# The wait for stored tables moved to the next norm, and the first two attention units moved around the fourth query tile

## What was changed

The wait of VectorE for the stores of the tables in buffers 2 and 3 moves from ahead of the first `f_half` of `second_norm` to ahead of its `norm_half(0, ...)`. `scores(0)` moves from behind the fourth query tile to ahead of it, `scores(1)` to its middle, behind `rope_pair`; `soften(0)` and `soften(1)` move ahead of VectorE's rotation of the third and fourth tile, and `exps(0)` and `exps(1)` ahead of ScalarE's copies of the fourth. The functions themselves are unchanged.

```diff
@@ -754,26 +754,6 @@
             last = value_blocks(h)
         last.then_inc(tile_done, 1)
         g.after(2)
-        starts("qproj")
-        for t, banks in enumerate(((6, 7), (0, 1), (2, 3), (6, 7))):
-            u = g.n % 2
-            g.after()
-            pe.wait_ge(w_split, g.parts(1))
-            if t == 1:
-                pe.wait_ge(sem("v_copied"), 1)
-            elif t:
-                pe.wait_ge(sem("qraw"), 2 * (t - 1))
-            for m in range(2):
-                if m:
-                    pe.wait_ge(w_split, g.parts())
-                for k in range(DC):
-                    if t == m == 0:
-                        pe.wait_ge(h_ready, H_AT["q"] + k + 1)
-                    last = products(bank(banks[m]), u * TILE + (m * DC + k) * P, chunk(h_hi, k), chunk(h_lo, k), k == 0, k == DC - 1)
-                if m == 0:
-                    rope_pair()
-            last.then_inc(tile_done, 1)
-
         def scores(j):
 
             n, gkv = UNIT[j]
@@ -797,6 +777,30 @@
                                         kdup[p0:p0 + 64, k0 + lo:k0 + 256], start=False, stop=(hh >= 2))
             last.then_inc(sem("s_done"), 1)
 
+        starts("qproj")
+        for t, banks in enumerate(((6, 7), (0, 1), (2, 3), (6, 7))):
+            u = g.n % 2
+            g.after()
+            pe.wait_ge(w_split, g.parts(1))
+            if t == 1:
+                pe.wait_ge(sem("v_copied"), 1)
+            elif t:
+                pe.wait_ge(sem("qraw"), 2 * (t - 1))
+            if t == 3:
+                scores(0)
+            for m in range(2):
+                if m:
+                    pe.wait_ge(w_split, g.parts())
+                for k in range(DC):
+                    if t == m == 0:
+                        pe.wait_ge(h_ready, H_AT["q"] + k + 1)
+                    last = products(bank(banks[m]), u * TILE + (m * DC + k) * P, chunk(h_hi, k), chunk(h_lo, k), k == 0, k == DC - 1)
+                if m == 0:
+                    rope_pair()
+                    if t == 3:
+                        scores(1)
+            last.then_inc(tile_done, 1)
+
         def turned(j):
 
             pe.wait_ge(sem("p_ready"), j + 1)
@@ -845,8 +849,6 @@
             if m:
                 last.then_inc(tile_done if t < 2 else sem("oproj_half"), 1)
 
-        scores(0)
-        scores(1)
         rope_pair()
         for j in range(UNITS):
             turned(j)
@@ -1473,8 +1475,25 @@
         act.wait_ge(sem("plane_zero"), 1)
         nc.scalar.activation(unit_r[:, :], ident[:, :], ACT.Copy)
         nc.scalar.activation(band_r[:, :], masks[:, 256:512], ACT.Copy).then_inc(sem("band_set"), 1)
+        def exps(j):
+
+            b, lo = (j % 2) * 24, 0 if UNIT[j][0] else P
+            act.wait_ge(sem("nm_ready"), j + 1)
+            if j >= 2:
+                act.wait_ge(sem("pt_psum"), j - 1)
+            elif j == 0:
+                act.wait_ge(sem("plane_re"), 1)
+            for hh in range(4):
+                o = (j % 2) * 1024 + hh * 256 + lo
+                nc.scalar.activation(s_sb[:, o:o + 256 - lo], bank(2 * (j % 2) + hh // 2, 256 - lo, off=256 * (hh % 2) + lo), ACT.Exp, scale=0.125,
+                                     bias=mx[:, b + 4 + hh:b + 5 + hh], accum_out=mx[:, b + 12 + hh:b + 13 + hh])
+            nc.scalar.activation(mx[:, b + 16:b + 20], mx[:, b + 8:b + 12], ACT.Exp).then_inc(sem("exp_done"), 1)
+
         C["qraw"].n = 1
         for t, banks in enumerate(((6, 7), (0, 1), (2, 3), (6, 7))):
+            if t == 3:
+                exps(0)
+                exps(1)
             act.wait_ge(tile_done, tile_at(g.n))
             for m in range(2):
                 act.wait_ge(rope_done, C["qraw"].now())
@@ -1493,20 +1512,6 @@
                     ins.then_inc(sem("k_copied"), 1)
             g.after()
 
-        def exps(j):
-
-            b, lo = (j % 2) * 24, 0 if UNIT[j][0] else P
-            act.wait_ge(sem("nm_ready"), j + 1)
-            if j >= 2:
-                act.wait_ge(sem("pt_psum"), j - 1)
-            elif j == 0:
-                act.wait_ge(sem("plane_re"), 1)
-            for hh in range(4):
-                o = (j % 2) * 1024 + hh * 256 + lo
-                nc.scalar.activation(s_sb[:, o:o + 256 - lo], bank(2 * (j % 2) + hh // 2, 256 - lo, off=256 * (hh % 2) + lo), ACT.Exp, scale=0.125,
-                                     bias=mx[:, b + 4 + hh:b + 5 + hh], accum_out=mx[:, b + 12 + hh:b + 13 + hh])
-            nc.scalar.activation(mx[:, b + 16:b + 20], mx[:, b + 8:b + 12], ACT.Exp).then_inc(sem("exp_done"), 1)
-
         def copy_weights(j):
 
             n, gkv = UNIT[j]
@@ -1538,8 +1543,6 @@
             act.wait_ge(tile_done, tile_at(g.n + 2 + i))
             take(LATE[i], 1, LATE_BANKS[i])
 
-        exps(0)
-        exps(1)
         for j in range(UNITS):
             copy_weights(j)
             output_hi(j)
@@ -1966,7 +1969,7 @@
                     dve.wait_ge(dve_step, steps[i - 1])
                     nc.vector.tensor_tensor(xc, xc, halved(f, chunks[i - 1], h), ADD).then_inc(x_ready, 1)
 
-        def second_norm(f_half, post, gains, dst_hi, dst_lo, shift=None):
+        def second_norm(f_half, post, gains, dst_hi, dst_lo, shift=None, stored=()):
 
             f_half(0, 0)
             f_half(1, 0)
@@ -1984,6 +1987,8 @@
             rstd_of(0)
             post_halves(1, (2,), post)
             rstd_on_all()
+            for s in stored:
+                dve.wait_ge(s, 32)
             norm_half(0, gains, dst_hi, dst_lo, shift)
             split_lo()
             post_halves(1, (3, 4, 5, 6, 7), post)
@@ -2356,10 +2361,6 @@
                         turns5(0)
                         turns5(1)
                     tiles(f"ffn{layer}_out_b", add_out, (out_chunk, 1), splits="last", then=more_turns5 if layer else constants5, last=2)
-            if layer:
-                for k in (2, 3):
-                    dve.wait_ge(sem(f"tab_stored{k}"), 32)
-
             def add_half(t, h):
                 free, u = evacuated(t, h)
                 d = halved(f, 6 + t, h)
@@ -2367,7 +2368,7 @@
 
             post = lambda c: v("ffn_post", 8 * layer + c)
             if layer:
-                second_norm(add_half, post, lambda c: gain[:, c:c + 1], h_hi, h_lo, lambda c: mod[:, c:c + 1])
+                second_norm(add_half, post, lambda c: gain[:, c:c + 1], h_hi, h_lo, lambda c: mod[:, c:c + 1], (sem("tab_stored2"), sem("tab_stored3")))
             else:
                 second_norm(add_half, post, lambda c: v("kv_norm", c), a_hi, a_lo)
 
@@ -2395,12 +2396,6 @@
         g.after()
         dve.wait_ge(sem("b_landed"), 16)
         early5(0)
-        for t in range(4):
-            if t < 2:
-                split_lo()
-            rope(g.n % 2)
-            g.after()
-
         def soften(j):
 
             n, gkv = UNIT[j]
@@ -2424,6 +2419,16 @@
             one = ident[:, :].rearrange("p (o k) -> p o k", o=1).broadcast_to([P, 4, P])
             nc.vector.tensor_tensor(as3(rec_diag[:, :], 4), one, rec, MUL).then_inc(sem("p_ready"), 1)
 
+        for t in range(4):
+            if t < 2:
+                split_lo()
+            if t == 2:
+                soften(0)
+            if t == 3:
+                soften(1)
+            rope(g.n % 2)
+            g.after()
+
         def output_lo(j):
 
             n, gkv = UNIT[j]
@@ -2432,8 +2437,6 @@
             nc.vector.tensor_tensor(as3(h_lo[:, :], DC)[dst], as3(bank(7, 256), 2), as3(h_hi[:, :], DC)[dst].bitcast(f32),
                                     SUB).then_inc(sem("o_split"), 1)
 
-        soften(0)
-        soften(1)
         weigh(0)
         dve.wait_ge(sem("c_landed"), 16)
         for j in range(UNITS):
```

## What the kernel has to compute

```python
q = rope(h @ w_q, cos, sin)                       # 16 heads of 64, 4 key heads
s = einsum('bnqhgd,bnkhd->bnhgqk', q / 8, kk)     # 4 blocks of 128 queries, 256 keys each
s = where(valid, s, NEG_INF)
m = maximum(max(s, axis=-1), sink)
p = exp(s - m)
denom = sum(p, axis=-1) + exp(sink - m)
o = einsum('bnhgqk,bnkhd->bnhgqd', p, vv) / denom
...
x = x + rms_norm(conv_glu_ffn(rms_norm(x, g1), ...), g2)   # second feed-forward
...
h = modulate(rms_norm(x, g3), shift, scale)       # input of the S5 layer, whose
                                                  # scan uses tables of cos and sin
```

## Where the time went without the edit

| | |
|---|---|
| time, median of 3 runs | 2452.32 us (2451.9 to 2454.26) |
| the profiled execution: its time, its span | 2454.99 us, 2453.0 us |
| TensorE matmul busy | 2330.9 us (95%) |
| VectorE busy | 1490.4 us (61%) |
| ScalarE busy | 1097.0 us (45%) |
| GpSimd busy | 392.5 us (16%) |
| share of the chain that ended last | PE 82%, DVE 11%, ACT 3%, issue 2%, POOL 1%, DMA 1% |
| from 480 to 600 us: PE busy, granted clock | 102.01 of 120 us, 0.94 |
| from 1050 to 1110 us: PE busy, granted clock | 42.88 of 60 us, 0.83 |

### One profiled run, no edit

The page is one execution under the profiler, slowest core; times in us unless marked ns, Lnnn a source line. Parts: engine busy times, 40 slices in busy tenths (PEclk is TensorE's granted clock), DMA queues, the critical chain, the costliest instruction groups (busy, mean ns, idle before and its releaser), DMA issues.

```text
span 2453.0 us, 34935 instructions
## 1 busy us (share of the span) xinstructions
PE 2330.9 (95%) x12834; PEld 1961.3 (80%) x12834; DVE 1490.4 (61%) x2213; ACT 1097.0 (45%) x1768; POOL 392.5 (16%) x408
## 2 busy tenths in 40 slices
PE   8999999788889999979898999999999999999998
PEld 7788888666788788777688888888877778888887
DVE  5785788857578858868745423426767753542433
ACT  5653553445555443644344412325457862431331
POOL 0120122322322212230010000010014421000001
PEclk9999999899999999989999999999999999999999
DMA  5345453122235455434222222222221212222222
GB/s 205 137 174 194 177 184 111 69 69 87 89 118 200 168 167 187 166 131 178 92 88 84 102 86 103 87 93 89 98 78 37 70 53 88 103 88 100 103 86 69
DMA packets 56348, 282.51 MB, mean 115 GB/s; under 512 B 7996, under 2 KB 19008, under 8 KB 28336
## 3 DMA queue, kind: packets, MB, share of 16 engines
q1 hardware_dynamic: 34144, 213.85, 24.3%
q0 software_dynamic: 12560, 58.80, 6.8%
q10 hardware_dynamic: 9536, 8.39, 1.0%
HBM read 265.15 MB, written 15.86 MB: 115 GB/s over the span
## 4 chain that ended last, share of the span: by engine, by line
PE 82%; DVE 11%; ACT 3%; issue 2%; POOL 1%; DMA 1%; SPq 0%; DVEq 0%; ACTq 0%; POOLq 0%
PE ps L481 23%; PE ps L482 23%; PE ps L483 23%; DVE w_lo L1876 3%; PE ps L1031 1%; PE ps L1033 1%; PE ps L1032 1%; PE ps L1071 1%; DVE tg L1941 1%; POOL sqsum L2829 1%; ACT w_hi L1145 1%; PE ps L810 1%; PE ps L1087 1%; DVE x L1967 1%; PE ps L999 1%
## 5 line engine op out<-in xcount | busy, mean ns | idle before, releaser
L481 PE MATMUL ps<-h_hi,w_hi 128*128 128x512 f32 (+1 forms) x2016 | 742.1, 368 | 26.5 <-DVE w_lo L1876 12.0
L1876 DVE TENSOR_TENSOR w_lo<-raw,w_hi 128x1024 fp32r<-128x1024 f32 x386 | 508.8, 1360 | 405.1 <-ACT w_hi L1145 404.7
L482 PE MATMUL ps<-h_lo,w_hi 128*128 128x512 f32 (+1 forms) x2016 | 731.6, 363 | 0.0
L483 PE MATMUL ps<-h_hi,w_lo 128*128 128x512 f32 (+1 forms) x2016 | 731.3, 363 | 0.0
L1145 ACT ACTIVATE w_hi<-raw 128x1024 fp32r<-128x1024 f32 x386 | 386.8, 1052 | 417.8 <-PE ps L483 416.1
L481 PEld LDWEIGHTS ps<-h_hi,w_hi 128*128 128x128 f32 x2016 | 387.1, 192 | 92.8 <-issue 15.3
L481 PE MATMUL ps<-a_hi,w_hi 128*128 128x512 f32 (+1 forms) x1164 | 424.5, 365 | 14.0 <-DVE w_lo L1876 3.6
L482 PEld LDWEIGHTS ps<-h_lo,w_hi 128*128 128x128 f32 x2016 | 387.6, 192 | 57.6 <-issue 1.0
L483 PEld LDWEIGHTS ps<-h_hi,w_lo 128*128 128x128 f32 x2016 | 387.2, 192 | 57.2
L482 PE MATMUL ps<-a_lo,w_hi 128*128 128x512 f32 (+1 forms) x1164 | 422.0, 363 | 0.0
L483 PE MATMUL ps<-a_hi,w_lo 128*128 128x512 f32 (+1 forms) x1164 | 421.8, 362 | 0.0
(11 more groups left out here) (395 smaller groups left out, 2631.2 us busy)
## 6 DMA issues: line engine op xcount, KB each, us to landing
raw<-weights_dram SPq DMA_DIRECT2D x161, 1024.0 KB, 4.8
ada_w<-ada_dram POOLq DMA_DIRECT2D x48, 1024.0 KB, 5.1
raw<-weights_dram SPq DMA_DIRECT2D x32, 704.0 KB, 3.9
par<-par_dram SPq DMA_DIRECT2D x8, 1152.0 KB, 7.3
par_dram<-plane POOLq DMA_DIRECT2D x10, 512.0 KB, 3.8
tab<-tab_dram SPq DMA_DIRECT2D x8, 512.0 KB, 5.5
x_tok<-x_rows_dram SPq DMA_DIRECT2D x4, 512.0 KB, 6.2
x<-x_in_dram SPq DMA_DIRECT2D x1, 2048.0 KB, 14.4
```

Of the source, the lines that this page charges most:

```text
L481: nc.tensor.matmul(dst, w_hi[:, o:o + P], rhs_hi, start=start, stop=False)
L482: nc.tensor.matmul(dst, w_hi[:, o:o + P], rhs_lo, start=False, stop=False)
L483: return nc.tensor.matmul(dst, w_lo[:, o:o + P], rhs_hi, start=False, stop=last)
L1876: nc.vector.tensor_tensor(w_lo[:, o], raw[:, o], w_hi[:, o].bitcast(f32), SUB).then_inc(w_split, 1)
```

## Timing with the edit

The edit hardly moved the run time (-0.31%).

The kernel with the change takes 2445.75 us (median of 12 runs, 2443.11 to 2448.14); the kernel before took 2452.74 us in the same series (median of 12). The ratio is 0.9969, with a 95% interval of 0.9962 to 0.9977: faster by 0.31%, some 7.6 us by the ratio, against 8.0 forecast. A second series gave 0.9970 (0.9960 to 0.9980).

A forecast was written before the change was run, and what follows sets the result against it. The prediction took TensorE (95% busy) to bound the kernel, idling behind VectorE in both places. It summed 5.2 + 2.8 = 8.0 us off 2452.3 us to 2444.3 us, between 2441.0 and 2448.0.

The forecast's parts named there:

- The wait: End of second feed-forward: moving VectorE's 6.03 us wait for the table store gains 3.7 + 1.5 = 5.2 us.
- the norm behind would shift whole: End of second feed-forward: the norm chain behind the adds moves earlier as a whole with the 5.2 us.
- The expected clock part: End of second feed-forward: after its idle time TensorE runs slow, 0.41 us a matmul against 0.28, costing another 1.5 us.
- The attention: Start of attention: units 0 and 1 made during the fourth query tile, net gain 2.8 us.
- 0.7 us for the rotation that now waits for a copy: Fourth query tile: rotation matmuls must wait for the first copy out of the banks, a loss of about 0.7 us.
- 0.5 us for changes between kinds of matmul: Fourth query tile: three changes between matmul kinds, with the scores now inside the tile, cost some 0.5 us.
- the first term: Start of attention: maxima for units 0 and 1, with exponentials following, leave the path to the first diagonal, gaining 4.2 us.
- The way to the other side: Fourth tile: maxima and exponentials delay rotation or copies, TensorE stalls 5 us per unit, norm wait ends elsewhere: 2457.5 us; slower: 0.02.

## Review

### Why the prediction was right, and where not

**The measured outcome and its main cause.** The kernel became faster by 0.31% (ratio 0.9969, 0.9962 to 0.9977), from 2452.74 to 2445.75 us. The main cause is the wait of VectorE for the stored tables, moved from the front of the second feed-forward's last adds to the next norm. With that alone, the kernel gained 5.6 us (ratio 0.9977, 0.9966 to 0.9988); with the attention's new order alone, 2.7 us (0.9989, 0.9980 to 0.9998).

**The wait: right, in mechanism and size.** The prediction said that VectorE's 6.03 us in front of its first add held TensorE idle for 3.6 us and let its clock fall for another 1.5 us, that the adds do not touch the tables, and that the norm behind would shift whole: 5.2 us. The stretch around the norm (from the last pair of weight splits, VectorE's operations that write `w_lo`, ahead of the second feed-forward's norm to the first pair in it) went from 28.6 us to 23.3 us, 5.3 us shorter, and it was 23.3 us too with the moved wait alone. The expected clock part was there: before, the matmuls behind the idle time took 0.41 us, after the change 0.28 us. In two further traces with the wait in front (one of the attention's new order alone, one of the kernel before) the same stretch took 29.9 and 30.1 us at a granted clock of 0.83 instead of 0.86. So the wait cost 5.3 to 6.8 us, by how long the clock stayed low, and the trace that the prediction read was the mildest.

**What the prediction left open there.** It named TensorE's idle time as the cost and took the norm chain along. There are two paths. With the wait put between the two adds, the bank came free, but the stretch still took 27.3 us: the squares of the second chunk and the sum on GpSimd came late, TensorE waited 2.18 us for that sum, and behind it its matmuls took 0.41 us again. Freeing only the bank whose wait the profile shows under TensorE brought less than half of the gain in this stretch.

**The attention: the sum nearly right, its terms not.** Forecast was 2.8 us: 4.2 us of maxima and exponentials off the path, less 0.7 us for the rotation that now waits for a copy, less 0.5 us for changes between kinds of matmul. The copy's wait came as forecast (0.69 us). The step that failed is the first term: TensorE's wait for the first diagonal (the matrix of reciprocals behind which attention's first weights are turned) fell by 2.6 us, from 6.05 to 3.42 us, and not by 4.2. The trace of the kernel before, timeline of all engines, shows both reasons:

```profile
532.23 2.86 POOL L2941 TENSOR_TENSOR f<-tv,gl 128x512 f32<-128x512 f32 x2 [7.08 <-DVE gl L2390]
...
533.99 1.13 DVE L2411 SCALAR_TENSOR_TENSOR mx<-mx,vec 128x4 f32<-128x4 f32 x1
...
536.68 0.17 DVE L2411 SCALAR_TENSOR_TENSOR mx<-mx,vec 128x4 f32<-128x4 f32 x1
...
537.18 0.16 DVE L2419 TENSOR_TENSOR mx<-mx 128x4 f32<-128x4 f32 x1
...
537.38 0.18 DVE L2420 RECIPROCAL mx<-mx 128x4 f32<-128x4 f32 x1
```

The smaller reason, 0.4 us: the maxima end at 537.18. The sum of exponentials and its reciprocal behind them, up to 537.59, were counted in the 4.2 us, but they belong to the diagonal and stay on the path. The larger one: two operations that stay grew, the sum from 0.16 to 0.62 us and the diagonal from 0.69 to 1.50 us, 1.27 us together. The two reasons make up the 1.6 us that the term missed. They read two operands from SBUF while GpSimd adds the fourth tile. Before the change, one of the small operations on the maxima, started at 533.99 beside the same additions (GpSimd busy from 532.23 to 535.09), took 1.13 us and its twin for the next unit 0.17 us: about 1 us of the 4.2 us was this wait, and it did not leave with the maxima but passed to what came next. With GpSimd's additions held back until the diagonal was made, the operations took 0.16 and 0.69 us and TensorE's wait fell from 3.42 to 2.13 us. The Trainium skill, SBUF — State Buffer, section "SBUF: two separate sides", says that VectorE and GpSimd share a pair of ports as an exclusive lock, which a VectorE operation with two SBUF inputs also needs while GpSimd reads SBUF, and that the loser blocks for the whole instruction. By that rule, as an estimate, the diagonal issued at 533.45 waits until GpSimd ends at 534.40 and then takes its 0.69 us, to about 535.1: the trace agrees within 0.15 us, with its end at 534.95 and TensorE's start behind it at 535.00. The reciprocal between the sum and the diagonal, with one input, took 0.18 us beside the same GpSimd work.

No run measured the 0.5 us for changes between kinds of matmul by itself. The shorter wait less the copy's wait makes 1.9 us, and the stretch shrank by 1.6 us, so all other terms together came to about 0.3 us.

**What made up for it.** The stretch from the last weight splits ahead of attention to the first in it shrank by only 1.6 us (45.0 to 43.4), but the 65 us behind it by about another 1.6 us (64.6, 64.8 and 65.0 us with the old order, 63.1 to 63.4 with the new), at a granted clock of 0.92 to 0.95 before and 0.95 to 0.97 after. The prediction counted the clock in the norm and not here; what sets it here stays open. Two misses of nearly equal size cancelled, and that the attention's 2.8 us and with it the forecast of 2444.3 us came within 1.5 us of the measured median was in part luck. The three stretches together became 8.4 us shorter between one pair of traces and 10.3 us between another, against 7.6 us by the ratio (5.6 to 9.3).

**The way to the other side** (maxima and exponentials in the fourth tile stall TensorE) did not come. The exponentials of both units ended at 527.2 us in the changed kernel, and the copies of the fourth tile began at 528.95, when its product was done.

### What to carry to other kernels

A wait in an in-order queue belongs ahead of the first instruction that touches the buffer that it guards. To price such a wait, follow every consumer of the instruction it holds: here a bank for TensorE and a sum of squares through ScalarE and GpSimd, and only both together gave the 5.3 us. When work is pulled off a path, look at what else was running beside it: here a VectorE operation with two SBUF inputs that was due during a GpSimd addition took as much longer as if it had waited for it, before the change (1.13 us instead of 0.17), in the change (1.50 instead of 0.69) and with the additions moved (1.59 instead of 0.69). And a few microseconds saved in a stretch with pauses can come back in TensorE's clock, so compare the granted clock of the stretch and of the one behind it.

### What the runs showed of the hardware

TensorE's clock went back and forth between its two levels (granted 1.0 is 2.4 GHz, 0.5 is 1.2 GHz) in the stretches with pauses: 0.92 to 0.97 in attention's 63 to 65 us, with TensorE busy for 83 to 85% of them, against 1.00 in the feed-forward's 140 us below, busy for 98%. Small shifts in time changed the pattern. Delaying two GpSimd additions by 2.2 us against the rotation ahead of them (from 1.94 to 4.14 us behind its start) shortened TensorE's first wait by 1.3 us and its first group of matmuls from 2.07 to 1.37 us, and lengthened the 63 us behind by 1.9 us, with the same work on every engine.

The same code also differs between executions. Far from the change, in the first half of the second feed-forward, these are the two traces of the unchanged kernel:

```profile
742.90:883.20 140.30, 137.10 (x636) 113.85 (x635) 109.22 (x134) 64.94 (x82) 33.54 (x24) 1.00 0.53 182
```

```profile
743.60:885.50 141.90, 138.70 (x636) 115.41 (x635) 109.15 (x134) 65.01 (x82) 33.54 (x24) 0.99 0.51 180
```

636 matmuls took 137.1 us in one and 138.7 us in the other, at a granted clock of 1.00 and 0.99. The stretch from 659.1 to 875.6 us, between the same two weight splits, took 216.5 us in the first of these two traces, in both of the change and in the one with the later additions, at a granted clock of 0.98, and 219.8 to 220.4 us in the other four, at 0.96. Two of those four, with the wait put back in front or between the adds, run the change's own instructions up to there, so the order does not decide this. Such steps add up to several microseconds over the span: two profiled executions of the kernel before had spans of 2453.0 and 2458.2 us. A gain of 2 us can't be read from two spans; it can be read from a stretch between the same instructions, of which the one up to attention repeated within 0.1 us in every trace of the same order.
